# Down projections of a two-layer decoder by one level of Strassen's scheme

## The diff under test

The hidden pieces 2k and 2k+1 (of 11 pairs) give the two halves of the inner dimension, tokens 0 to 255 and 256 to 511 the two halves of the rows, columns 0 to 511 and 512 to 1023 the two halves of the columns. The down product is done as seven block products, P1 to P7, each of 11 pieces x 2 token tiles x 3 matmuls of 128 x 128 by 512, in place of eight. Weight sums: in each of the 11 steps of gate and up, a pair of weight pieces is fetched on ScalarE's DMA queue, VectorE makes three of its four quarters the sums that the scheme needs (four operations of 128 x 512), and 1 MB goes to a scratch in memory, read back during the down product. Activation sums: four VectorE operations of 128 x 256 a step. The high and low splits of activations and their sums move from the steps into the down product; the weights' low parts for its slots 4 to 29 move from GpSimd to VectorE. The down product has 42 slots of two pieces x 512 columns (a few of one piece). Results common to two blocks are kept and added on VectorE (`p1_kept`, `u2_kept`, `tmp`); the last product, P4, belongs to the lower tokens' left columns, and its last pieces run tile 2 first, then tile 3. Modulation block 10 moves from layer 0's down product to layer 1's mixer, block 11 from there into layer 1's gate and up steps. On SyncE layer 1's loop over steps is unrolled. The last normalization's scale and shift of token tile 0 moves from GpSimd to VectorE.

The core of the diff (the order of hunks follows the file: tables, loads, GpSimd, ScalarE, TensorE, VectorE):

```diff
+HALF_K = FC // 2
+B_OF = {"P1": (False, 0), "P5": (True, 1), "P6": (True, 0), "P2": (False, 2), "P3": (False, 3), "P7": (True, 3), "P4": (True, 2)}
+def down_slots():
+    pairs = [(k, min(2, HALF_K - k)) for k in range(0, HALF_K, 2)]
+    table = [(op, k, n) for k, n in pairs for op in (("P1", "P5", "P6") if k else ("P6", "P1", "P5"))]
+    return table + [(op, k, n) for op in ("P2", "P3", "P7", "P4") for k, n in pairs]
+DOWN = down_slots()
+N_DOWN = len(DOWN)
+LO_FROM, LO_TO = 4, 30
+HELD = 38
...
+    def down_source(layer, m, kk):
+        op, k0, _ = DOWN[m]
+        k = k0 + kk
+        combined, q = B_OF[op]
+        r, c = divmod(q, 2)
+        if combined:
+            return bass.AP(combo_dram.tensor, (HALF_K * layer + k) * P * 2048 + c * 1024 + r * 256, [[2048, P], [512, 2], [1, 256]])
+        return bass.AP(wstream.tensor, (STAGES[f"down{layer}0"][0] + k // 2) * P * SLOT + 2 * c * PANEL + 512 * (k % 2) + r * 256,
+                       [[SLOT, P], [PANEL, 2], [1, 256]])
...
+    def down_lo(engine, d, m):
+        s = d + m
+        if m in (HELD, HELD + 1):
+            r = by_half(raw[:, s % RAW, :])
+            return engine.tensor_tensor(held_tile(m, 1), r, held_tile(m, 0).bitcast(F32), ALU.subtract)
+        n = slot_width(s)
+        return engine.tensor_tensor(w_lo[:, s % RING, 0:n], raw[:, s % RAW, 0:n], w_hi[:, s % RING, 0:n].bitcast(F32), ALU.subtract)
...
+            for s in range(x, x + LO_FROM):
+                split(s, s % RING)
+            pool.wait_ge(sem("w_lo_ready"), x + LO_TO)
+            for m in range(LO_TO, N_DOWN):
+                pool.wait_ge(sem("w_hi_ready"), x + m + 1)
+                down_lo(nc.gpsimd, x, m).then_inc(sem("w_lo_ready"), 1)
...
+        def combos_in(layer, j, half, odd):
+            if not isinstance(j, int) or j:
+                act.wait_ge(sem("combo_stored"), 16 * j + 16 * HALF_K * layer)
+            act.dma_start(combos[:], down_pair(layer, half, odd)).then_inc(sem("combo_landed"), 16)
+        def combos_out(layer, j):
+            act.wait_ge(sem("combo_step"), 4 * j + (4 * HALF_K * layer + 4))
+            at_ = j + HALF_K * layer
+            act.dma_start(combo_dram[at_] if isinstance(j, int) else combo_dram[bass.ds(at_, 1)].rearrange("s p n -> p (s n)"),
+                          combos[:].rearrange("q a x -> q (a x)")).then_inc(sem("combo_stored"), 16)
...
+        def down(layer):
+            d = SLOTS[f"down{layer}"][0]
+            normalize = normalizer(2 * layer + 1)
+            def hi(m):
+                to_hi(d + m, (d + m) % RING)
+            def a_hi(k):
+                act.wait_ge(sem("s_step"), 4 * (HALF_K * layer + k + 1))
+                if k < 2:
+                    act.wait_ge(sem("combo_stored"), 16 * HALF_K * (layer + 1))
+                else:
+                    act.wait_ge(sem("slot_done"), d + 3 * (k // 2 - 1))
+                nc.scalar.activation(a_hl[k % 4][:, 0, :], hid_cols(k, 0, 3), ACT.Copy).then_inc(sem("x_hi_ready"), 1)
+            def b1_hi(k):
+                act.wait_ge(sem("x_ready"), N_SPLIT * layer + SPLIT["a", k])
+                nc.scalar.activation(hid_parts(k, 0, 2), hid_cols(k, 3, 2), ACT.Copy).then_inc(sem("x_hi_ready"), 1)
+            def b2_hi(k):
+                if k == 0:
+                    act.wait_ge(sem("slot_done"), d + 15)
+                nc.scalar.activation(hid_parts(k, 2), hid_cols(k, 5), ACT.Copy)
+                nc.scalar.activation(a22_hi(k), hid_cols(k, 6), ACT.Copy
+                                     ).then_inc(sem("x_hi_ready"), 1)
+            a_hi(0)
+            a_hi(1)
+            for g in range(6):
+                hi(3 * g + 3)
+                for k in (2 * g + 2, 2 * g + 3):
+                    if k < HALF_K:
+                        a_hi(k)
+                for k in (2 * g, 2 * g + 1):
+                    if k < HALF_K:
+                        b1_hi(k)
+                if g == 5:
+                    act.wait_ge(sem("slot_done"), d + 16)
+                    for r in range(2):
+                        i = nc.scalar.activation(p1_kept(r), by_half(ps[:, 2 * r, :]), ACT.Copy)
+                    i.then_inc(sem("p1_copied"), 1)
+                hi(3 * g + 4)
+                hi(3 * g + 5)
+            for k in range(HALF_K):
+                hi(21 + k)
+                b2_hi(k)
...
-                for b in range(2):
-                    act.wait_ge(sem("prod_ready"), 2 * j + (FC * layer + 1 + b))
-                    dst = hid_hi[:, b, :] if first else hid_hi[:, bass.ds(2 * j + b, 1), :].rearrange("p o t -> p (o t)")
-                    nc.scalar.activation(dst, tmp[:, b, :], ACT.Copy).then_inc(sem("hid_hi_ready"), 1)
-            step(0, True)
-            with act.Fori(1, FC // 2) as j:
-                step(j)
+                    to_hi(4 * j + (s0 + s), (s0 + s) % RING, True, landed(s0, (s0 + s) % RING))
+                if following:
+                    combos_in(layer, j + 1, *following)
...
+            bank = {"P1": 0, "P2": 0, "P5": 1, "P3": 1, "P6": 5, "P7": 5, "P4": 4}
...
+            def product(op, m, k, r):
+                x_hi, x_lo = (x[:, tile_of(r)] for x in x_of(op, k))
+                w_h, w_l = w_of(m, k % 2)
+                o = ps[:, bank[op] + 2 * r, :]
+                if m in (HELD, HELD + 1):
+                    o = by_half(o)
+                begin, end = k == 0 and op in ("P1", "P5", "P6", "P4"), k == HALF_K - 1
+                pe.matmul(o, x_lo, w_h, start=begin, stop=False, skip_group_check=True)
+                pe.matmul(o, x_hi, w_h, start=False, stop=False, skip_group_check=True)
+                return pe.matmul(o, x_hi, w_l, start=False, stop=end, skip_group_check=True)
...
+            for m, (op, k0, n) in enumerate(DOWN):
+                if m == HELD:
                     break
-                for k in held if i != 1 or tb < 3 else (18, 19, 20, 17, 21):
-                    if tb == 0:
-                        slot_waits(first + k)
-                        pe.wait_ge(sem(ready[0]), ready[1] + k + 1)
-                    m = rows_of(tb, k)
-                    if tb == 3:
-                        m.then_inc(sem("slot_done"), 1)
-                if tb < 3:
-                    m.then_inc(sem("y_full"), 1)
-                if tb == 2 and i < 3:
+                slot_waits(d + m)
+                if k0 == 0:
+                    first_wait(op)
+                for k in range(k0, k0 + n):
+                    x_wait(op, k)
+                    for r in range(2):
+                        mm = product(op, m, k, r)
+                        if r == 0 and k == HALF_K - 1 and op in ("P3", "P7"):
+                            mm.then_inc(sem("upper_full"), 1)
+                mm.then_inc(sem("slot_done"), 1)
+            for r in range(2):
+                for m in range(HELD, N_DOWN):
+                    _, k0, n = DOWN[m]
+                    if r == 0:
+                        slot_waits(d + m)
+                    for k in range(k0, k0 + n):
+                        if r == 0:
+                            x_wait("P4", k)
+                        mm = product("P4", m, k, r)
+                    if r:
+                        mm.then_inc(sem("slot_done"), 1)
+                if r == 0:
+                    mm.then_inc(sem("upper_full"), 1)
+                if r == 0 and layer == 0:
+                    pe.wait_ge(sem("c22_added"), 2)
                     turn(i, 0)
...
+            def lower_right(r):
+                dve.wait_ge(*((sem("slot_done"), end - 6) if r else (sem("upper_full"), 3 * layer + 2)))
+                link(V.tensor_tensor(ps[:, 2 * r + 1, :], ps[:, 5 + 2 * r, :], tmp[:, r, :], ALU.add))
+                gated(2 * r + 1, 1)
+                ins = added(2 + r, 1, 2 * r + 1, ALPHA)
+                ins.then_inc(sem("c22_added"), 1)
+                dve.wait_ge(sem("c22_added"), 2 * layer + r + 1)
+                link(V.bn_stats(stats[:, 2 * (2 + r) + 1, :], xa[:, 4:8, 2 + r, :]))
+            def lower_left(r):
+                y = by_half(ps[:, 5 + 2 * r, :])
+                link(V.tensor_tensor(y, y, p1_kept(r), ALU.add))
+                gated(5 + 2 * r, 0)
+                link(added(2 + r, 0, 5 + 2 * r, ALPHA))
+            def lower_last(r):
+                tb = 2 + r
+                dve.wait_ge(*((sem("slot_done"), end) if r else (sem("upper_full"), 3 * layer + 3)))
+                gated(4 + 2 * r, 0)
+                added(tb, 0, 4 + 2 * r, 1.0).then_inc(sem("r_ready"), 1)
+                dve.wait_ge(sem("r_ready"), TB * i + tb + 1)
+                link(V.bn_stats(stats[:, 2 * tb, :], xa[:, 0:4, tb, :]))
+                V.bn_aggr(mv[:, tb, :], stats[:, 2 * tb:2 * tb + 2, :].rearrange("p a b -> p (a b)")).then_inc(sem("mv_ready"), 1)
+                if i < 3 or tb < 3:
+                    shift(tb)
+            def last_block():
                 tb = TB - 1
-                for b in range(2):
...
+            if i % 2:
+                residual(0)
+                residual(1)
```

(141 more changed lines are left out.)

326 lines of the change are left out of this document (200 added, 126 removed).

## The program it belongs to

```
D_MODEL = 1024; SEQ = 512; DEPTH = 2; D_FF = 2816
def swiglu(h, w1, w3, w2):
    return (jax.nn.silu(h @ w1) * (h @ w3)) @ w2      # (512,1024)@(1024,2816) twice, (512,2816)@(2816,1024)
...
hf = x * (1.0 + sc_f) + sh_f
yf = swiglu(hf, ffn_w1[layer], ffn_w3[layer], ffn_w2[layer])
x = layer_norm(RES_ALPHA * x + (1.0 + g_f) * yf, ln_g[layer, 1], ln_b[layer, 1])
```

## Where the time went without the edit

| | |
|---|---|
| median of 3 runs | 1319.57 us (1317.67 to 1320.23) |
| the profiled execution's own time | 1321.48 us |
| its span | 1319.7 us |
| TensorE (PE) busy over the span | 1274.8 us, 97% |
| VectorE, ScalarE, GpSimd busy | 609.9, 477.2, 508.7 us |
| first and last `out_rows` matmuls of layer 0's down product | start at 529.9 us, end near 655 us |
| PE busy from 529.9 to 655 us | 123.05 of 125.10 us |
| granted TensorE clock, mean | 0.996 |
| moved by DMA | 176.00 MB, 133 GB/s in the mean |

### Its profile

The page is one execution under the profiler, slowest core; times in us unless marked ns, Lnnn a source line. Parts: engine busy times, 40 slices in busy tenths (PEclk is TensorE's granted clock), DMA queues, the critical chain, the costliest instruction groups (busy, mean ns, idle before and its releaser), DMA issues.

```text
span 1319.7 us, 17000 instructions
## 1 busy us (share of the span) xinstructions
PE 1274.8 (97%) x6430; PEld 1059.8 (80%) x6430; DVE 609.9 (46%) x936; ACT 477.2 (36%) x679; POOL 508.7 (39%) x209
## 2 busy tenths in 40 slices
PE   7999999999999999999999999989999999999996
PEld 6877887788888888888787777978888888878884
DVE  5489868867544444500649333467861111110005
ACT  3443354543232323212332555453532232322122
POOL 0243432324453535444226233211354444444444
PEclk9999999999999999999999999999999999999998
DMA  9982654523465556743236622221133322234312
GB/s 333 189 166 74 223 161 128 191 81 117 170 223 175 206 181 232 193 126 96 94 112 217 185 74 82 75 95 33 64 100 99 100 99 95 95 96 140 98 49 64
DMA packets 95915, 176.00 MB, mean 133 GB/s; under 512 B 16059, under 2 KB 63947, under 8 KB 95732
## 3 DMA queue, kind: packets, MB, share of 16 engines
q1 hardware_dynamic: 92136, 170.76, 42.0%
q10 hardware_dynamic: 3724, 4.48, 1.2%
HBM read 171.74 MB, written 4.52 MB: 134 GB/s over the span
## 4 chain that ended last, share of the span: by engine, by line
PE 78%; issue 10%; POOL 4%; DVE 4%; DMA 2%; ACT 1%; SPq 0%; POOLq 0%; DVEq 0%; ACTq 0%
PE ps L1171 15%; PE ps L1173 15%; PE ps L1172 15%; PE ps L1203 5%; PE ps L1205 5%; PE ps L1204 5%; POOL w_lo L715 3%; PE ps L1344 2%; PE ps L1345 2%; PE ps L1346 2%; DMA ada_raw<-astream 1%; DVE ada_acc L1902 1%; PE ps L1697 1%; PE ps L1597 1%; PE ps L1599 1%
## 5 line engine op out<-in xcount | busy, mean ns | idle before, releaser
L715 POOL TENSOR_TENSOR w_lo<-raw,w_hi 128x1024 fp32r<-128x1024 f32 x192 | 476.7, 2487 | 769.1 <-ACT w_hi L769 768.9
L1171 PE MATMUL ps<-h_lo,w_hi 128*128 128x512 f32 (+2 forms) x1064 | 398.0, 374 | 7.3 <-POOL w_lo L715 4.9
L1173 PE MATMUL ps<-h_hi,w_lo 128*128 128x512 f32 (+2 forms) x1064 | 394.0, 370 | 0.0
L1172 PE MATMUL ps<-h_hi,w_hi 128*128 128x512 f32 (+2 forms) x1064 | 393.8, 370 | 0.0
L769 ACT ACTIVATE w_hi<-raw 128x1024 fp32r<-128x1024 f32 x198 | 208.2, 1057 | 468.8 <-DMA raw<-wstream 174.6
L1171 PEld LDWEIGHTS ps<-h_lo,w_hi 128*128 128x128 f32 (+1 forms) x1064 | 200.4, 188 | 45.6 <-issue 7.8
L1173 PEld LDWEIGHTS ps<-h_hi,w_lo 128*128 128x128 f32 (+1 forms) x1064 | 200.3, 188 | 34.7
L1172 PEld LDWEIGHTS ps<-h_hi,w_hi 128*128 128x128 f32 (+1 forms) x1064 | 200.5, 188 | 33.4
L2362 DVE TENSOR_TENSOR tmp<-tmp,ps 128x512 f32<-128x512 f32 x44 | 30.2, 687 | 245.0 <-PE ps L1173 245.0
L1203 PE MATMUL ps<-w_hi,hid_lo 128*128 128x512 f32 x336 | 131.0, 390 | 1.7 <-issue 1.7
L1204 PE MATMUL ps<-w_hi,hid_hi 128*128 128x512 f32 x336 | 130.7, 389 | 0.0
(11 more groups left out here) (291 smaller groups left out, 1548.0 us busy)
## 6 DMA issues: line engine op xcount, KB each, us to landing
raw<-wstream SPq DMA_DIRECT2D x205, 512.0 KB, 4.2
ada_raw<-astream SPq DMA_DIRECT2D x80, 512.0 KB, 4.6
ada_first<-astream SPq DMA_DIRECT2D x16, 256.0 KB, 6.6
ada_first<-astream SPq DMA_DIRECT2D x8, 512.0 KB, 10.5
ln_rows<-row_scratch SPq DMA_DIRECT2D x3, 1024.0 KB, 6.7
skew_scratch<-f_scratch ACTq DMA_DIRECT2D x1, 2304.0 KB
xa<-xT SPq DMA_DIRECT2D x4, 512.0 KB, 8.6
out<-xa SPq DMA_DIRECT2D x3, 512.0 KB, 3.5
```

What stands on the lines that cost most here:

```text
L715: nc.gpsimd.tensor_tensor(w_lo[:, slot, :], raw[:, slot % RAW, :], w_hi[:, slot, :].bitcast(F32), ALU.subtract).then_inc(sem("w_lo_ready"), 1)
L1171: pe.matmul(o, w_h, x_l, start=start, stop=False)
L1172: pe.matmul(o, w_h, x_h, start=False, stop=False)
L1173: return pe.matmul(o, w_l, x_h, start=False, stop=stop)
```

## Timing with the edit

Slower: a run takes 0.52% more time than it did.

| | before | after |
|---|---|---|
| median | 1320.23 us (5 runs, 1317.67 to 1321.52) | 1327.27 us (5 runs, 1325.52 to 1327.55) |
| ratio to before | | 1.0052, 95% interval 1.0038 to 1.0067 |
| the profiled execution's own time, span | 1321.48, 1319.7 us | 1326.98, 1325.2 us |
| TensorE, VectorE busy | 1274.8, 609.9 us | 1254.8, 901.2 us |
| moved by DMA | 176.00 MB | 239.51 MB |

A forecast was written before the change was run, and what follows sets the result against it. TensorE was taken to bound the kernel where the change acts: 1319.6 - 29.9 for removed matmuls + 2 for handovers and starts = 1291.7, less a little at the tail, gave 1291 us, range 1286 to 1303.

The forecast's parts named there:

- What a matmul costs and how many go: Down products: 0.227 us per matmul, 66 of 528 removed, worth 15.0 us a layer, 29.9 us in all.
- Both hide: Gate and up steps: VectorE's added sums (4 x 0.69 and about 1.5 us) and scratch transfers hide under 21.8 us of matmuls.
- memory traffic, the rival: Layer 0's gate and up steps: follow-up theory that added traffic slows awaited loads; cutting it would give about 1310 us.
- At handovers and starts 2 us: Handovers between phases and starts of the down products: an allowance of 2 us over both layers.
- Nearly no wait: Down products' first phase: VectorE's 7.0 us and ScalarE's 6.1 us of splits fit under 8.2 us of matmuls.
- strongest way to the other side: Down products' first phase: serial splits take 13.1 us against 8.2 a group, losing 59 us, ending at 1350 us.
- The tail: After the last matmuls: same form through GpSimd's two passes at 2.35 us, no gain beyond half a microsecond.

## Afterwards

### Why the prediction was wrong

- **What a matmul costs and how many go.** 66 of 528 matmuls of 0.227 us fewer in each layer: right. In a stretch without waits the new products also start 0.227 us apart. Cut at the same events the two layers' down parts are 10.3 and 10.4 us shorter, where 15.0 us each were forecast. In layer 1 the 462 matmuls took 110.3 us, where 104.7 us would be theirs at 0.227 us; waits of 2.1 and 0.7 us and slow matmuls behind them account for most of the rest.
- **"Both hide": the step that failed.** The prediction added 4 x 0.69 us of weight sums and 1.5 us of activation sums to VectorE in each gate and up step of 21.8 us, 4.3 us in all, and took them as hidden under TensorE. Over seven whole steps of layer 0 (350.69 to 504.64 us before, 358.94 to 519.05 us after) VectorE had waited 46.2 us for TensorE, 6.6 us a step: that was the room. The sums took 71.6 us, 10.2 us a step: 4.5 for the weights' and 5.8 for the activations'. The low parts that moved out gave back 1.8 us a step. VectorE's busy time rose from 68.2 to 124.4 us, 8.0 us a step, and its waits for TensorE were gone, so it became the pace. At the forecast's own 4.3 us the sums would have fitted; what it had wrong is their length in that stage. ScalarE's silus, which follow VectorE's products, came 23.2 us apart, where it had been 21.6 us, and the lag reached TensorE as some 14 us of waits and slow matmuls in the steps and one wait of 14.2 us behind them. **This is the main cause of the measured outcome: layer 0's gate and up stage, to the first down matmul, grew by 28.4 us, against the 20.7 us that the two down parts gave back.** Layer 1's steps, with eight modulation operations over ten steps in place of four a step, had the same slow sums and 84.7 us of room left, and the same stretch of it changed by -0.3 us.
- **Why the added work was longer than its price.** An activation sum of 128x256 takes 0.42 us while GpSimd is idle and about 2.5 us when one of GpSimd's 2.4 us subtractions is running. The kernel before already showed it: its own low parts of 128x512, priced at 0.69 us, took 0.94 us in the mean over layer 0's steps, although all of those from 397 us on took the 0.69 us. With GpSimd's subtractions cut to 32 of 1024 columns in layer 0's steps, all of VectorE's work and of the traffic kept, the sums took 0.425 us, VectorE waited for TensorE again, the steps took 21.6 us and the kernel 1306.3 us, 21 us less than with the full change; the weights were ready sooner there too, so the 21 us are not all shown to come through VectorE. With VectorE's weight sums cut to 16 columns and GpSimd's work whole it took 1313.7 us, and VectorE waited for TensorE again. With the added transfers of that stage cut to an eighth it took 1327.9 us, as the full change: memory traffic, the rival, had no part in the change's own loss. The Trainium skill says in "SBUF — State Buffer", section "Who interferes with whom", that a VectorE instruction with two inputs in SBUF contends with a GpSimd instruction that reads SBUF; the trace agrees, by 0.42 against 2.5 us, and the products with one input in PSUM stayed at 0.68 to 0.69 us in all kernels.
- **"At handovers and starts 2 us": a second step that failed.** Layer 0's down product alone began behind 14.2 us of idle TensorE. About 4 us of it was an order in VectorE's queue: with the products and the modulation put ahead of the first activation splits the wait was 10.4 us and the kernel 1324.9 us. The wait was also 10.4 us when GpSimd's subtractions in the steps were cut short, and 10.1 us with the weight sums cut. How the rest divides between VectorE's lateness and the store of the last sums was not measured.
- **"Nearly no wait" in the first phase of the down products.** Right for that phase, and the forecast's strongest way to the other side, VectorE and ScalarE splitting in series there, did not come: VectorE still waits for ScalarE by 1.5 to 3.6 us a group, and TensorE does not stop. The waits came later, where ScalarE's queue holds weight splits behind a normalization that waits for VectorE: 4.8 us in layer 0, 2.1 us in layer 1. With two more splits put ahead of each normalization the kernel took 1325.5 us, layer 1's wait was gone and layer 0's was 2.8 us; what keeps those 2.8 us stays open.
- **The tail.** From the last matmul to the end 12.2 us, before 13.1: the forecast allowed a gain of up to half a microsecond, and 0.9 came. What was missed is that VectorE's chain of residuals and sums stands just behind TensorE: in the kernel with the splits put ahead layer 1's down product was 3.6 us shorter, and the end came only 0.6 us sooner.

In one sentence: a removal from the engine with the work of 97% of the span was priced well matmul by matmul, while the additions to an engine at half load were priced by rows that do not fall under its neighbour's work, and not by what that neighbour and VectorE itself do in the stage where they fall.

### What to carry to other kernels

Before work is put on an engine that looks half idle, take the stage where it lands and read that engine's idle time there by releaser: only the waits for the engine that bounds the stage are room, the waits for its own loads are not. Price an added operation by rows of the same operand kinds beside the same neighbour: here a VectorE sum with both inputs in SBUF took up to 2.2 us longer when it started under a GpSimd subtraction of 2.4 us (128x256: 0.42 to 2.5 us, 128x512: 0.69 to 2.9 us). And when a wait in an in-order queue is taken away, look at what it had kept apart, transfers included.

### What the runs showed of the hardware

- Taking away a wait made the kernel 27 us slower (1354.3 us for 1327.3). With ScalarE's store of the sums put behind two weight splits, GpSimd's subtractions moved from VectorE's activation sums onto its weight sums; the two kinds together stayed as long (71.6 and 70.3 us over seven of layer 0's steps), but VectorE's waits for the modulation's loads rose from 31.5 to 41.3 us. Those loads now go out together with the 1 MB load of weight pieces; that this delays them was not tested.
- Making an operation smaller need not make it short. Cut to 16 of 512 columns, the first weight sum of a step still took 1.36 us in the mean under GpSimd's subtractions, and the third and fourth 0.175 us. The whole 128x512 sum took 0.69 us with those subtractions cut short.
- A wait of a few microseconds costs more than itself. After the 2.1 us wait at 1290.58 us the granted clock from 1290 to 1295 us was 0.66 in the mean and matmuls started 0.43 us apart (the 1.2 GHz level) from 1291.70 to 1294.26, then 0.227 us again; eleven from 1290.58 on took 4.11 us in place of 2.49, 1.6 us more. After the 14.2 us wait twelve took 4.95 us in place of 2.72. The windows view of the kernel after shows it around the 4.8 us wait in layer 0, with the columns TensorE, its weight loads, VectorE, ScalarE, GpSimd busy, clock, DMA share, GB/s:

```profile
645.00:650.00 5.00, 0.67 (x3) 0.56 (x4) 3.92 (x6) 3.27 (x7) 3.11 (x2) 0.97 0.00 0
650.00:655.00 5.00, 5.00 (x17) 4.00 (x16) 0.36 (x1) 4.34 (x5) 3.38 (x3) 0.69 0.66 210
655.00:660.00 5.00, 5.00 (x24) 4.13 (x23) 4.76 (x8) 1.82 (x2) 5.00 (x3) 1.00 0.51 159
```

The Trainium skill, "TensorE: Matmul & The Clock Gate", section "Wait — 56ns, not 53.3ns?", gives 426.7 ns from start to start for 512 columns at the lower level (1.2 GHz) and 215.7 ns at the upper (2.4 GHz). The trace agrees with the first (0.43 us); for the second it has 227 ns with these operands, and the measurement stands.
